# Two sets of q, k, v parts in the stick-breaking stage, projection pieces towards its late steps, logits ahead of the turned weights

### Which function is being tuned?

```python
h = x @ w_in[l]
...
def stick_breaking_attention(q, k, v):      # A[t,s] = beta[t,s] * prod_{s<j<t} (1 - beta[t,j]), s < t
    def one_block(args):                    # one block of 128 queries
        mask = key_pos[None, :] < q_pos[:, None]
        z = jnp.einsum('bhqd,bhkd->bhqk', q_blk, kf)
        log_beta = jax.nn.log_sigmoid(z)
        log_rem = jnp.where(mask, jax.nn.log_sigmoid(-z), 0.0)
        later = lax.cumsum(log_rem, axis=3, reverse=True) - log_rem
        w = jnp.where(mask, jnp.exp(log_beta + later), 0.0)
        return jnp.einsum('bhqk,bhkd->bhqd', w, vf)
...
mix = (gates[:, :, 0] * y_sb + gates[:, :, 1] * y_ret) @ w_mix_o[l]
```

### What does the change do?

There are two sets of the q, k and v parts and of `beta`; pair p uses set p % 2. The second set lies where `acc` lies, so each of `acc`'s eight tiles is written to HBM once the retention branch is in it, and read back behind the stick stage; the stick branch's remainders wait for that. The projections of the next pair come in the order k, q, v; k and q are copied and subtracted straight from PSUM into the set not in use, and v is turned at step 1 of its own pair, through the PSUM banks of the turned weights. In steps 0 to 3 two pieces of a half projection (of eight) lie at each of two places of a step, in steps 4 to 7 four. The logits of step g come ahead of the turned weights of step g - 1. Both heads' masks are one operation. GpSimd's splits of a weight chunk lie at steps 2, 5 and 7, each in two halves between the heads.

```diff
@@ -83,6 +83,17 @@
 
         x_hi = sb(ctx, "x_hi", [P, KT, SEQ], F32R)
         x_lo = sb(ctx, "x_lo", [P, KT, SEQ], F32R)
+        sq_hi, sq_lo, sk_hi, sk_lo, sv_hi, sv_lo, beta = [], [], [], [], [], [], []
+
+        def stick_set(stack, j):
+            for to, name in ((sq_hi, "sq_hi"), (sq_lo, "sq_lo"), (sk_hi, "sk_hi"), (sk_lo, "sk_lo")):
+                to.append(sb(stack, f"{name}{j}", [P, SEQ], F32R))
+            for to, name in ((sv_hi, "sv_hi"), (sv_lo, "sv_lo")):
+                to.append(sb(stack, f"{name}{j}", [P, QT, P], F32R))
+            beta.append(sb(stack, f"beta{j}", [P, 2, SEQ]))
+
+        with ExitStack() as st:
+            stick_set(st, 1)
         acc = sb(ctx, "acc", [P, KT, SEQ])
         w_raw = sb(ctx, "w_raw", [P, 2, D])
         w_hi = [sb(ctx, f"w_hi{s}", [P, D], F32R) for s in range(2)]
@@ -119,15 +130,14 @@
 
         with ExitStack() as st:
             sb_out = sb(st, "sb_out", [P, 4, SEQ])
-            gate_sb = sb(st, "gate_sb", [P, EARLY, SEQ])
-            next_vT, next_v, next_k, next_q = gate_sb[:, 0, :], gate_sb[:, 1, :], gate_sb[:, 2, :], gate_sb[:, 0, :]
             with ExitStack() as s2:
-                sq_hi, sq_lo = sb(s2, "sq_hi", [P, SEQ], F32R), sb(s2, "sq_lo", [P, SEQ], F32R)
-                sk_hi, sk_lo = sb(s2, "sk_hi", [P, SEQ], F32R), sb(s2, "sk_lo", [P, SEQ], F32R)
-                sv_hi, sv_lo = sb(s2, "sv_hi", [P, QT, P], F32R), sb(s2, "sv_lo", [P, QT, P], F32R)
-                beta = sb(s2, "beta", [P, 2, SEQ])
+                stick_set(s2, 0)
                 stick = sb(s2, "stick", [P, 2, SEQ + 1])
                 wT_hi, wT_lo = sb(s2, "wT_hi", [P, 2, SEQ], F32R), sb(s2, "wT_lo", [P, 2, SEQ], F32R)
+                vT = sb(s2, "vT", [P, SEQ])
+            for pieces in (sq_hi, sq_lo, sk_hi, sk_lo, sv_hi, sv_lo, beta):
+                pieces.reverse()
+            gate_sb = sb(st, "gate_sb", [P, EARLY, SEQ])
             with ExitStack() as s2:
                 sbo_hi, sbo_lo = sb(s2, "sbo_hi", [P, 4, SEQ], F32R), sb(s2, "sbo_lo", [P, 4, SEQ], F32R)
                 gate_late = sb(s2, "gate_late", [P, KT - EARLY, SEQ])
...
@@ -362,10 +384,10 @@
                 n = (g % QT + 1) * P
                 for hd in range(2):
                     pool.wait_ge(stick_scanned, 2 * g + hd + 1)
-                    pool.tensor_tensor(beta[:, hd, 0:n], beta[:, hd, 0:n], stick[:, hd, SEQ - n + 1:SEQ + 1], ALU.mult
-                                       ).then_inc(w_ready, 1)
-                    if hd == 0 and g in FILL_STARTS:
-                        single(FILL_STARTS[g] + 1)
+                    pool.tensor_tensor(beta[g % 2][:, hd, 0:n], beta[g % 2][:, hd, 0:n],
+                                       stick[:, hd, SEQ - n + 1:SEQ + 1], ALU.mult).then_inc(w_ready, 1)
+                    if g in FILL_SPLITS:
+                        (single_lo if hd else single_hi)(FILL_SPLITS[g])
             split(CH_GSB + 1, CH_MIX + 2 - CH_GSB - 1, 8 * P)
             residual(n1, U_MIX, CH_MIX, False, D, True)
...
@@ -517,12 +539,13 @@
                     for j in range(2):
                         pe.wait_ge(unit_drained[j], U_SB // 2 + 2)
                 pe.wait_ge(z_read, 2 * g)
-                if qt == 0:
-                    pe.wait_ge(qk_split, 2 * p)
+                if p and qt == 0:
+                    pe.wait_ge(fill_drained, 6 * p - 2)
+                a_hi, a_lo, b_hi, b_lo = sq_hi[p % 2], sq_lo[p % 2], sk_hi[p % 2], sk_lo[p % 2]
                 for c0 in range(0, n, HALF):
                     c1 = min(n, c0 + HALF)
-                    for l, r, start, stop in ((sq_hi, sk_lo, True, False), (sq_hi, sk_hi, False, False),
-                                              (sq_lo, sk_hi, False, True)):
+                    for l, r, start, stop in ((a_hi, b_lo, True, False), (a_hi, b_hi, False, False),
+                                              (a_lo, b_hi, False, True)):
                         for hd in range(2):
                             rows = slice(hd * SB_DIM, (hd + 1) * SB_DIM)
                             x = pe.matmul(unit[:, hd, c0:c1], l[rows, q], r[rows, c0:c1], start=start, stop=stop,
@@ -533,9 +556,19 @@
             def turn_w(g, hd):
                 pe.wait_ge(w_ready, 2 * g + hd + 1)
                 pe.wait_ge(wt_split, 2 * g + hd)
+                if hd == 0 and g % QT == 1 and g > QT:
+                    pe.wait_ge(sv_split, g // QT)
                 for b in range(g % QT + 1):
-                    x = pe.transpose(aux[:, b // 4, b % 4 * P:(b % 4 + 1) * P], beta[:, hd, b * P:(b + 1) * P], ident[:])
+                    x = pe.transpose(aux[:, b // 4, b % 4 * P:(b % 4 + 1) * P], beta[g % 2][:, hd, b * P:(b + 1) * P],
+                                     ident[:])
                 x.then_inc(wt_ready, 1)
+
+            def turn_next_v(p):
+                pe.wait_ge(fill_drained, 6 * p)
+                pe.wait_ge(wt_split, 2 * QT * p + 2)
+                for b in range(QT):
+                    x = pe.transpose(aux[:, b // 4, b % 4 * P:(b % 4 + 1) * P], vT[:, b * P:(b + 1) * P], ident[:])
+                x.then_inc(v_turned, 1)
 
             def sb_values(g, hd):
                 p, qt = divmod(g, QT)
@@ -552,26 +585,20 @@
                 v = slice(hd * SB_DIM, (hd + 1) * SB_DIM)
                 for b in range(qt + 1):
                     keys = slice(b * P, (b + 1) * P)
-                    x = triple(out, sv_hi[:, b, v], sv_lo[:, b, v], wT_hi[:, hd, keys], wT_lo[:, hd, keys],
+                    x = triple(out, sv_hi[p % 2][:, b, v], sv_lo[p % 2][:, b, v], wT_hi[:, hd, keys], wT_lo[:, hd, keys],
                                b == 0, b == qt)
                 if qt % 2 and hd:
                     x.then_inc(sbo_ready, 1)
 
-            def fill(use, piece):
+            def fill(use, ks):
                 kind, c, hf = fill_use(use)
-                if piece == 0:
-                    pe.wait_ge(fill_drained, use)
-                if kind == "turn":
-                    for b in range(4):
-                        x = pe.transpose(aux[:, 3, b * P:(b + 1) * P], next_vT[:, (4 * hf + b) * P:(4 * hf + b + 1) * P],
-                                         ident[:])
-                    x.then_inc(fill_ready, 1)
-                    return
-                if piece == 0 and hf == 0:
-                    pe.wait_ge(w_split, c + 1)
                 s = c % 2
-                for k in range(4 * piece, 4 * piece + 4):
+                for k in ks:
                     wk = slice(k * P, (k + 1) * P)
+                    if k == 0:
+                        pe.wait_ge(fill_drained, use)
+                        if hf == 0:
+                            pe.wait_ge(w_split, c + 1)
                     x = pe.matmul(aux[:, 3, :], w_hi[s][:, wk], x_lo[:, k, half(hf)], start=(k == 0), stop=False,
                                   skip_group_check=True)
                     if k == 0 and hf == 0:
@@ -580,24 +607,30 @@
                               skip_group_check=True)
                     x = pe.matmul(aux[:, 3, :], w_lo[s][:, wk], x_hi[:, k, half(hf)], start=False, stop=(k == KT - 1),
                                   skip_group_check=True)
-                if piece == 1:
-                    x.then_inc(fill_ready, 1)
+                    if k == KT - 1:
+                        x.then_inc(fill_ready, 1)
 
             for g in range(STEPS + 1):
+                p, qt = divmod(g, QT)
+                if g < STEPS:
+                    logits(g)
                 if g:
                     turn_w(g - 1, 0)
                 if g < STEPS:
-                    logits(g)
-                    for use, piece in fill_slot(g, 0):
-                        fill(use, piece)
+                    fill(*fill_slot(g, 0))
                 if g:
                     turn_w(g - 1, 1)
-                    sb_values(g - 1, 0)
-                if g < STEPS:
-                    for use, piece in fill_slot(g, 1):
-                        fill(use, piece)
-                if g:
+                    if p and qt == 1:
+                        turn_next_v(p)
+                        fill(*fill_slot(g, 1))
+                        sb_values(g - 1, 0)
+                    else:
+                        sb_values(g - 1, 0)
+                        if g < STEPS:
+                            fill(*fill_slot(g, 1))
                     sb_values(g - 1, 1)
+                else:
+                    fill(*fill_slot(g, 1))
 
             pe.wait_ge(z_read, 2 * STEPS)
             for k in range(4):
...
                 act.wait_ge(unit_drained[1], n + U_GRET // 2)
                 act.activation(gate_ret[:], unit[:, 0, :], ACT.Sigmoid, bias=par[:, bass.ds(n + 56, 1)]
                                ).then_inc(unit_drained[0], 1)
+                act.wait_ge(unit_drained[1], n + (U_GRET // 2 + 1))
+                act.dma_start(ret_branch[bass.ds(n, 1)].rearrange("a p t -> p (a t)"),
```

(174 more changed lines are left out.)

### What did one profiled run look like?

One profiled execution on the slowest core, in us unless ns is written; L12 is line 12 of the kernel. 1 busy time (PEld: TensorE's weight loads), 2 busy tenths in 40 slices (PEclk: granted clock), 3 DMA queues, 4 the chain that ended last, 5 costly groups with the idle time before them and its releaser, 6 DMA issues.

```text
span 2207.1 us, 25718 instructions
## 1 busy us (share of the span) xinstructions
PE 2068.6 (94%) x10216; PEld 1712.9 (78%) x10216; DVE 825.6 (37%) x865; ACT 527.8 (24%) x744; POOL 994.3 (45%) x497
## 2 busy tenths in 40 slices
PE   7999999999989889898979998979999999999995
PEld 6888888788777777787768886768888888888884
DVE  5647457200165565325362225351222112112115
ACT  2413224101154455210152223151100000000013
POOL 4232232433344444345865545864444433433375
PEclk9999999999999999999979999989999999999997
DMA  5021020111100000011112110101111111111112
GB/s 185 32 74 67 29 86 29 39 49 49 44 20 20 20 20 29 29 48 38 59 46 77 57 57 29 48 29 48 48 48 48 48 48 48 48 56 48 44 42 76
DMA packets 31045, 107.95 MB, mean 49 GB/s; under 512 B 3472, under 2 KB 4880, under 8 KB 29968
## 3 DMA queue, kind: packets, MB, share of 16 engines
q1 hardware_dynamic: 27648, 93.56, 12.2%
q10 hardware_dynamic: 3344, 13.63, 1.7%
HBM read 102.99 MB, written 4.19 MB: 49 GB/s over the span
## 4 chain that ended last, share of the span: by engine, by line
PE 85%; DVE 8%; ACT 2%; issue 2%; POOL 1%; DMA 0%; POOLq 0%; DVEq 0%; ACTq 0%; SPq 0%
PE unit L415 23%; PE unit L421 23%; PE unit L419 23%; PE aux L575 2%; PE aux L579 2%; PE aux L581 2%; PE aux L393 1%; PE aux L395 1%; PE aux L394 1%; PE aux L537 1%; PE unit L528 1%; PE unit L393 1%; PE unit L395 1%; PE unit L394 1%; DVE ln_t L1434 1%
## 5 line engine op out<-in xcount | busy, mean ns | idle before, releaser
L269 POOL TENSOR_TENSOR w_hi<-w_raw,one 128x1024 fp32r<-128x1024 f32 (+1 forms) x130 | 244.8, 1883 | 886.7 <-PE unit L415 886.7
L415 PE MATMUL unit<-x_lo,w_hi 128*128 128x512 f32 x1440 | 563.9, 392 | 13.2 <-POOL w_lo L283 11.1
L421 PE MATMUL unit<-x_hi,w_lo 128*128 128x512 f32 x1440 | 561.8, 390 | 0.0
L419 PE MATMUL unit<-x_hi,w_hi 128*128 128x512 f32 x1440 | 561.6, 390 | 0.0
L272 POOL TENSOR_TENSOR w_lo<-w_raw,w_hi 128x1024 fp32r<-128x1024 f32 (+1 forms) x130 | 323.1, 2485 | 10.2
L415 PEld LDWEIGHTS unit<-x_lo,w_hi 128*128 128x128 f32 x1440 | 271.1, 188 | 72.2 <-POOL w_lo L283 11.1
L421 PEld LDWEIGHTS unit<-x_hi,w_lo 128*128 128x128 f32 x1440 | 271.0, 188 | 56.8
L419 PEld LDWEIGHTS unit<-x_hi,w_hi 128*128 128x128 f32 x1440 | 271.2, 188 | 55.8
L415 PE MATMUL unit<-a_lo,w_hi 128*128 128x512 f32 x608 | 240.0, 395 | 9.8 <-DVE a_lo L1346 9.8
L421 PE MATMUL unit<-a_hi,w_lo 128*128 128x512 f32 x608 | 238.9, 393 | 0.0
L419 PE MATMUL unit<-a_hi,w_hi 128*128 128x512 f32 x608 | 238.0, 391 | 0.0
(11 more groups left out here) (256 smaller groups left out, 3299.2 us busy)
## 6 DMA issues: line engine op xcount, KB each, us to landing
w_raw<-stream SPq DMA_DIRECT2D x156, 512.0 KB, 3.2
rope_sb<-rope ACTq DMA_DIRECT2D x8, 1024.0 KB, 6.5
w_raw<-stream SPq DMA_DIRECT2D x16, 448.0 KB, 3.2
acc<-xT ACTq DMA_DIRECT2D x8, 512.0 KB, 9.6
outT<-y_out SPq DMA_DIRECT2D x16, 256.0 KB, 2.1
mem_raw<-memT ACTq DMA_DIRECT2D x1, 1024.0 KB, 5.3
ident<-consts SPq DMA_DIRECT2D x1, 64.0 KB, 8.1
causal<-consts SPq DMA_DIRECT2D x1, 64.0 KB, 9.1
```

What stands on the lines that cost most here:

```text
L269: pool.tensor_tensor(w_hi[s][:, 0:width], w_raw[:, s, 0:width], one[:].to_broadcast([P, width]), ALU.mult).then_inc(w_hi_done, 1)
L415: x = pe.matmul(out, w_hi[s][:, wk], lo[:, k, cols], start=first, stop=False, skip_group_check=True)
L419: pe.matmul(out, w_hi[s][:, wk], hi[:, k, cols], start=False, stop=False, skip_group_check=True)
L421: last = pe.matmul(out, w_lo[s][:, wk], hi[:, k, cols], start=False, stop=(k == kts - 1), skip_group_check=True)
```

### How fast was the old version?

| | before |
|---|---|
| time, median of 3 runs | 2207.74 us (2206.86 to 2207.92) |
| time of the profiled execution | 2209.05 us |
| its span | 2207.1 us |
| PE busy | 2068.6 us (94%) |
| DVE, ACT, POOL busy | 825.6, 527.8, 994.3 us |
| PE share of the chain that ended last | 85% |
| DVE share of that chain | 8% |

### What happened to the run time?

Change in run time: +0.74%.

The changed kernel took 2223.84 us (2222.80 to 2224.57, 4 runs) against 2207.30 us in the same comparison: ratio 1.0074, 95% interval 1.0058 to 1.0090. That is 16.5 us slower; the forecast was 26 us faster.

A forecast was written before the change was run, and what follows sets the result against it. TensorE was taken to set the pace only while it has work beside the stick chain. Gaps 23.7 + 3, faster matmuls 4, less 4.5 for v's turn, make 26 us: 2182 us, range 2172 to 2197, faster 0.88.

The forecast's parts named there:

- the overlap: Steps 4 to 7, last pair too: whole pieces, about 24 matmuls or 5.8 us, under each step hide the scan.
- three gaps of 7.9 us: At pair ends, where TensorE has no projection piece left: three gaps of 7.9 us expected to go, 23.7 us.
- half of the last one: At the last pair's end: about 3 us of the 6.0 us gap expected to go.
- The 4 us of faster matmuls: At the pair ends, clock 0.90 and 0.78: with no gaps ahead, about 4 us credited for faster matmuls.
- The remainders of q and k: At the pair end: the two remainders, 4.1 us, and the copies before them are taken off it.
- The turn of v: At step 1: puts ScalarE, VectorE and values in a row, costing 1.5 us three times, 4.5 us.
- The reload of the summed branch: Behind the stick stage: 8 x 0.5 MB back from HBM, landing well before 50 us of gate projections end; counted as nothing.
- The rival that the forecast named: Stick stage: early steps become the loop and the reload delays weight loads; about 2216 us; chance of slower 0.07.
- Its first half: Steps 0 to 3: half the pieces and their ScalarE work becomes the loop, some 2 us in each of 16 steps.
- Its second half: Behind the stick stage: the reload holds up weight loads for two chunks; no separate size given.

### Why was the prediction wrong?

The forecast was 2182 us, 26 us faster; the change made the kernel 16.5 us slower, 2223.84 against 2207.30 us.

**The main cause is that GpSimd splits the weight chunks too late.** In the kernel before, a chunk was split two or three steps ahead of its first use. The change moved the splits of a pair's last chunk and of the next pair's first chunk to steps 5 and 7, one step ahead of their use, and placed the chunk's remainder behind the second head's weights of that step. TensorE then stood 25.0 us in 7 waits in front of the first matmul of these pieces, and behind the three waits of about 4.6 us, at the pair ends, it ran at a granted clock of 0.50. With the splits one step earlier, and nothing else changed, the kernel took 2192.22 us, 31.6 us less, and these waits were gone. With a step's logits behind the first turned weights, as in the kernel before, the late split cost 35.6 us (2215.43 against 2179.88).

**The step that failed** is the overlap. The forecast put whole projection pieces under steps 4 to 7 so that they hide the scan, and counted on three gaps of 7.9 us at the pair ends, and half of the last one, to go. It took for granted that a piece can run when TensorE comes to it. The pieces need split weights, and the forecast looked only at how the scan delays the values, not at where the same GpSimd, which multiplies beta with the scan's result, had to make the chunk. Its sum held 0 us for that, in place of 32 to 36. So the waits of 7.2 us at the first three pair ends became waits of 4.6 us with another cause, and four of 2.8 us came in at step 6. The 4 us of faster matmuls that the forecast credited for gaps that go did not come either: TensorE's busy time in the stage rose from 274.7 to 277.9 us.

**The second step that failed** was to give the new order, a step's logits ahead of the turned weights of the step before, no term at all. It cost 8.4 us as made (2223.84 against 2215.43 with it alone undone), and 12.3 us once the splits were in time. Both turns of a step share PSUM banks, so the second waits for the first to be split; with the logits ahead, ScalarE takes two sigmoids before it copies the first turn, and logits no longer stand between the turns. With the splits in time, the waits at the second turn were 22.7 us with the logits ahead and 3.7 us with them behind.

**What was right.** The remainders of q and k left the pair ends, and the values' wait of 28.9 us behind them is gone. With the splits in time, pieces in the late steps were worth 20.0 us: the kernel with no pieces in steps 6 and 7 took 2212.20 us. But only 7.1 of these 20 us were waits, where the forecast counted mostly on gaps; for the rest the same matmuls took longer, 282.0 us of busy time at a granted clock of 0.93 against 268.0 us at 0.99. The turn of v, estimated at 4.5 us, showed 5.5 us: 2.4 us of waits before it and 3.1 us at the values behind it. The reload of the summed branch from HBM held VectorE 17.5 us, but was through 39 us ahead of the first matmul that needs what VectorE made then. With both faults mended the kernel took 2179.88 us, 2 us from the forecast. There the waits in the stage were 20.6 us less than before (39.3 to 18.7), where the forecast's gaps and turn of v come to 22.2, and the busy time was 7.2 us less (274.7 to 267.5), where it had 4. The terms that were in the sum thus had about the right total, and two were missing.

**The rival that the forecast named** (early steps bound by ScalarE at about 2 us in each of 16 steps, and the reload in front of weight loads, 2216 us) came near the time, in the main by luck. Its first half was there, but smaller: the waits at the turned weights were 14.4 us in 20 waits, not 32 us, and 9.4 us of them lay in steps 1 to 3. In the kernel with four pieces at each place of the early steps, those were gone. Its second half was not there: the reload put no wait for weights among TensorE's waits up to 1060 us. And it does not hold the main cause, the late split.

### What carries over to other kernels?

When work is moved later to fill a gap, walk back from it through everything that prepares it, and place that in the program order of its own engine with room to spare: an engine that is busy for less than half of the span (GpSimd here, 45%) can still be the one that everything waits for, when its next task stands behind one that comes late. When two transposes share a buffer, what frees it should come first in the queue of the engine that does so, and the other work of TensorE belongs between the two. And price a gap with the clock behind it: here some of the gain was not in waits at all.

### What did the runs show of the hardware that was not expected?

GpSimd and VectorE held each other up. GpSimd's copy of a chunk into its high part, 1.89 us at its shortest, took 3.88 us when it began at 661.63 us, 0.3 us behind the start of a scan of 1,024 columns that ran until 663.83 us. The other way round, a scan of 128 columns took 2.45 us when it began 0.17 us behind the start of GpSimd's remainder of 2.33 us, and 0.41 us at the same step with the splits early and GpSimd idle. In both cases the later one ended about its own length after the earlier one had (1.68 us after, of 1.89; 0.29 us after, of 0.41). The Trainium skill, page "SBUF — State Buffer", section "Who interferes with whom", says that a VectorE instruction with two SBUF inputs contends with a GpSimd instruction that reads SBUF, and that the port pair which the two engines share is an exclusive lock. These two pairs in the trace agree. The median of the 12 copies in this stage was 3.35 us, so in the median about 1.5 us of a split came from the scan beside it, and 2.0 us at the pair ends (3.88 against 1.89). The waits for the late split were longer, 2.8 and 4.6 us, so by these rows it would have come too late without the scans as well; no run tried it.

The granted clock weighed as much as some of the waits. Behind a wait of 4.6 us at a pair's end it stood at 0.50 for 5 us in which TensorE was busy throughout. The two kernels with the splits one step earlier, whose waits were at most 2.5 us, had 0.99 over the stage, and needed 268 us of busy time for matmuls that took 278 us in the changed kernel, at 0.95, and 282 us, at 0.93, in the one with no pieces in steps 6 and 7.
